# Two attention layers on one core: each job's value products moved ahead of the turn of the next job's softmax weights

### What does this kernel compute?

```python
for i in range(DEPTH):
    a = nsa_mixer(x, positions, ...) if i % 2 == 0 else moba_mixer(x, positions, ...)
    x = layer_norm(ALPHA * x + a, ln1_g[i], ln1_b[i])
    f = swiglu(x, ffn_wg[i], ffn_wu[i], ffn_wd[i])
    x = layer_norm(ALPHA * x + f, ln2_g[i], ln2_b[i])

# inside a mixer, for each head
s = jnp.einsum('bqgrd,bkgd->bgrqk', qc, kwc) * scale
p = masked_softmax(s, mw)
o_win = jnp.einsum('bgrqk,bkgd->bqgrd', p, vwc)
```

### What was edited?

In the function that issues the attention jobs on TensorE, the call that turns job i's weights moves from ahead of the value products of job i-1 to behind them. The waits of both functions go with them, and no other engine's program changes. After the loop, the value products of the last job follow its turn, as they did, now with nothing between.

```diff
--- before.py
+++ after.py
@@ -1284,7 +1284,6 @@
                         rows_by_weights(u + c, 0, 0, SUM_BANK[0][c], tiles=range(3))
                         pe.wait_ge(a_lo_ready, a0 + 4)
                         rows_by_weights(u + c, 0, 0, SUM_BANK[0][c], tiles=range(3, 4))
-                    turn_probs(j0 + i)
                     if i == 1:
 
                         pe.wait_ge(evac, NSA_CHUNKS + (MOBA_CHUNKS if j0 > 0 else 0))
@@ -1292,6 +1291,7 @@
                             pe.wait_ge(e_cmpT_ready, 1)
                     if i >= 1:
                         weigh_values(job, j0, i - 1, a0)
+                    turn_probs(j0 + i)
                 weigh_values(job, j0, jobs - 1, a0)
```

### What does the profiler show before the change?

How to read it: one execution, slowest core, us unless ns; L and a number is a source line. 1 busy time by engine, 2 the same in 40 slices (tenths; PEclk the granted TensorE clock), 3 DMA queues, 4 the chain that set the end, 5 groups by cost and what they waited for, 6 DMA issues and landing times.

```text
span 651.3 us, 8472 instructions
## 1 busy us (share of the span) xinstructions
PE 638.6 (98%) x3261; PEld 510.6 (78%) x3261; DVE 400.9 (62%) x509; ACT 309.6 (48%) x435; POOL 16.3 (3%) x56
## 2 busy tenths in 40 slices
PE   8999999999999999999999999999999999999995
PEld 6877766787888888888877887778788888888874
DVE  4884688868564454455577755787685544555437
ACT  5573588934544333334443455784363333344420
POOL 2000000001000000000000000000100000000001
PEclk9999999999999999999999999999999999999998
DMA  8983430037565454555533753323566555555301
GB/s 307 408 344 130 137 122 3 2 129 227 225 259 182 179 181 179 190 190 190 193 130 129 259 194 129 130 75 121 193 239 243 181 187 190 187 193 193 129 1 65
DMA packets 18718, 113.03 MB, mean 174 GB/s; under 512 B 2816, under 2 KB 3328, under 8 KB 6016
## 3 DMA queue, kind: packets, MB, share of 16 engines
q1 hardware_dynamic: 16528, 102.65, 43.4%
q10 hardware_dynamic: 1008, 5.77, 2.2%
q0 software_dynamic: 1152, 4.19, 2.0%
HBM read 111.56 MB, written 1.05 MB: 173 GB/s over the span
## 4 chain that ended last, share of the span: by engine, by line
PE 89%; DVE 8%; ACT 1%; DMA 1%; issue 0%; DVEq 0%; ACTq 0%
PE ps L1053 25%; PE ps L1055 25%; PE ps L1054 25%; PE ps L1232 3%; PE ps L1265 2%; DVE w_lo L693 2%; PE ps L1247 2%; PE ps L1331 2%; DVE bn L934 1%; DVE x L948 1%; PE ps L1236 1%; DVE x L929 1%; PE ps L1120 1%; PE ps L1172 1%; DVE x L956 1%; PE ps L1251 1%
## 5 line engine op out<-in xcount | busy, mean ns | idle before, releaser
L693 DVE TENSOR_TENSOR w_lo<-raw,w_hi 128x2048 fp32r<-128x2048 f32 (+2 forms) x101 | 220.1, 2185 | 102.6 <-ACT w_hi L419 102.4
L1053 PE MATMUL ps<-w_hi,a_hi 128*128 128x512 f32 x592 | 235.4, 398 | 1.2 <-DVE w_lo L693 1.1
L419 ACT ACTIVATE w_hi<-raw 128x2048 fp32r<-128x2048 f32 (+2 forms) x101 | 184.3, 1830 | 98.8 <-PE ps L1055 89.7
L1055 PE MATMUL ps<-w_hi,a_lo 128*128 128x512 f32 x592 | 231.1, 390 | 0.0
L1054 PE MATMUL ps<-w_lo,a_hi 128*128 128x512 f32 x592 | 230.8, 390 | 0.0
L1053 PEld LDWEIGHTS ps<-w_hi,a_hi 128*128 128x128 f32 x592 | 111.2, 188 | 25.1 <-DVE w_lo L693 1.8
L1055 PEld LDWEIGHTS ps<-w_hi,a_lo 128*128 128x128 f32 x592 | 111.2, 188 | 23.7
L1054 PEld LDWEIGHTS ps<-w_lo,a_hi 128*128 128x128 f32 x592 | 111.4, 188 | 21.6
L1053 PE MATMUL ps<-w_hi,h_hi 128*128 128x512 f32 x160 | 62.5, 390 | 0.0
L1055 PE MATMUL ps<-w_hi,h_lo 128*128 128x512 f32 x160 | 62.4, 390 | 0.0
L1054 PE MATMUL ps<-w_lo,h_hi 128*128 128x512 f32 x160 | 62.3, 389 | 0.0
(11 more groups left out here) (149 smaller groups left out, 466.8 us busy)
## 6 DMA issues: line engine op xcount, KB each, us to landing
raw<-stream SPq DMA_DIRECT2D x94, 1024.0 KB, 4.8
arena<-w ACTq DMA_DIRECT2D x4, 1024.0 KB, 12.8
rows<-norms POOLq DMA_DIRECT2D x8, 512.0 KB, 4.9
x_cols_raw<-x_cols SPq DMA_DIRECT2D x4, 256.0 KB, 6.4
raw<-stream SPq DMA_DIRECT2D x2, 512.0 KB, 7.5
x<-x_rows ACTq DMA_DIRECT2D x1, 1024.0 KB, 4.7
out<-x SPq DMA_DIRECT2D x3, 256.0 KB, 2.1
raw<-stream ACTq DMA_DIRECT2D x2, 256.0 KB, 4.7
```

Of the source, the lines that this page charges most:

```text
L419: return nc.scalar.activation(dst, src, ACT.Copy, scale=scale)
L693: return nc.vector.tensor_tensor(dst, a, b, ALU.subtract)
L1053: nc.tensor.matmul(dst, hi, m_hi, start=start, stop=False)
L1055: return nc.tensor.matmul(dst, lo, m_hi, start=False, stop=stop)
```

### How fast was the old version?

| | |
|---|---|
| time, median of 3 runs | 652.84 us (652.84 to 652.88) |
| profiled execution | 653.01 us, span 651.3 us |
| mean granted TensorE clock | 0.996 of full speed |
| TensorE matmul busy | 638.6 us (98%) |
| TensorE weight load busy | 510.6 us (78%) |
| VectorE busy | 400.9 us (62%) |
| ScalarE busy | 309.6 us (48%) |
| chain that ended last | TensorE 89%, VectorE 8%, ScalarE 1%, DMA 1% |

### What happened to the run time?

The kernel now needs 0.57% more time.

The changed kernel took 656.75 us (median of 4 runs, 656.55 to 656.92) against 652.86 us for the kernel before (4 runs, 652.84 to 653.26): 1.0057 of its time, 95% interval 1.0045 to 1.0069, slower by 3.9 us.

A forecast was written before the change was run, and what follows sets the result against it. The prediction took TensorE to bound the attention loop, and summed +1.8 (tile-shape changes) +1.7 (waits at the ends) -0.4 (start of the first attention) = +3.1 us, giving 655.9 us, range 654.0 to 657.2.

The forecast's parts named there:

- TensorE sets the pace in the loop: Attention loop: TensorE is busy 23.10 of 23.10 us over eight steady jobs, so only its longer work or waits count.
- An extra change of tile shape, 20 times 0.09 us, +1.8: About 18 loop jobs and the two last ones: four tile-shape changes per job instead of three, +1.8 us in all.
- The last value products wait for their copy, 0.9 and 0.8 us, +1.7: End of each attention: last value product directly follows its turn and waits for the copied weights, +1.7 us over both layers.
- The start of layer 0 gains 0.4 us: Start of first attention: first value products fill the second turn's 0.37 us wait for VectorE's scaling, -0.4 us.
- No new wait in the loop: Inside the loop: the copy, 0.9 us, still fits under the next scores, 1.2 us, adding nothing.
- The strongest way to the other side, the layer norm takes the waits up: Shape changes hide under weight loads, layer norm absorbs end waits: 652.4 us; chances given: faster 0.05, within 0.2% 0.12.

### Why was the prediction right?

The direction was right and the measured 656.75 us lies inside the range of 654.0 to 657.2; the likeliest case, 655.9, was 0.85 us low. The kernel is slower by 3.9 us mainly because TensorE makes 20 more changes of the shape of its matmul tiles, which cost some 2.2 us, and because the last value products of each attention now wait for the copy of weights that TensorE has just turned, 1.56 us of new wait. A wait in the second layer that the prediction had not seen adds 0.6 us, and a wait at the start that is gone gives back 0.5. With the order changed in the loops alone the kernel took 655.33 us, with the last step of each attention changed alone 655.26, against 653.11 for the kernel before beside them: either part alone costs about 2.2 us, and the changes of shape lie in both. That is more than the whole together, because in the second layer the whole hides a wait of the one part under a wait of the other.

By the traces the two attentions became 3.80 us longer (2.05 in layer 0, 1.75 in layer 1). The steps of the prediction, each against its part of that:

- **TensorE sets the pace in the loop.** Right. Eight jobs took 23.10 us before and 24.05 after, all of it shown as busy on TensorE. A busy share of 100% before and after hides the whole cost of the loop, because the records' ends are modelled and neighbours overlap; only the distance between starts shows it.
- **An extra change of tile shape, 20 times 0.09 us, +1.8.** Right in mechanism; the measured cost is some 2.2 us, by subtraction, and that the forecast came so near is in part luck. The price of a clean change was too low: a step that waits for nothing went from 2.63 to 2.79 us, 0.11 from the mask to the value products (0.33 us where the turn followed after 0.22) and 0.05 because the first weight load of the turn stands beside its matmul instead of 0.10 us ahead, which I had not seen. Against that, in layer 0 every other turn had come just as VectorE finished scaling and had no early weight load before either: two jobs together went from 5.77 to 6.01 us, 0.12 each. The count of 20 holds, but not where I had put them: the last step of each loop and the steps with projection rows change shape as often as before, which leaves 16 in the loops, and each end has two more, not one. With the value products put in the middle of the turn, where their copy had ended 0.7 us before, a clean step took the same 2.80 us: the cost is that of the neighbours and not of the copy. The Trainium skill, on the page TensorEngine Tiling (Array Packing), section Key Properties, says that changing the tiling mode drains the TensorE; the traces fit that, at 0.31 us from start to start across such a change against 0.22 without one.
- **The last value products wait for their copy, 0.9 and 0.8 us, +1.7.** Right in mechanism, and 1.56 us by the traces. In both layers 1.28 us pass from the turn's last pair to the product, 0.97 more than without a wait; the 0.86 us that I took counted from the start of the copy, and TensorE could have gone on 0.10 us before that. In layer 1 not 0.1 but 0.38 us of it had been waited before, so 0.59 is new. With the last step changed alone layer 0 grew by 1.27 us and layer 1 by 0.82: these waits, with the two changes of shape at each end.
- **The start of layer 0 gains 0.4 us.** Right. The second turn had come 0.76 us behind its mask, 0.54 more than without a wait; that is gone, since the first value products fill the time. Less the change of shape in that step, the opening of the layer took 10.94 us instead of 11.33.
- **No new wait in the loop.** Wrong, and the largest thing left out of the sum. I had weighed the copy, which does fit under the scores, but not the second wait inside the function that was moved: from the third job of layer 1 on, value products wait until VectorE has taken the rest (a_lo, what is left beside the rounded part) of the output of two jobs earlier out of their PSUM bank. Moved ahead of the turn, they no longer stand behind a wait for VectorE's scaling that covered it. Two of them started 0.29 us late; with VectorE taking that rest ahead of the scaling, layer 1 was 0.60 us shorter and the late starts were gone.
- **The strongest way to the other side, the layer norm takes the waits up.** Did not happen: between the end of the first attention and the loop of the second lie 279.60 us before and 279.62 after.

Put together, the forecast was +1.8 +1.7 -0.4 = +3.1 us, and the traces show +2.2 +1.56 -0.54 +0.58 = +3.8. The 2.2 is what the other parts leave of the 3.80; that no further small wait hides in it is not shown, but 20 changes at the 0.08 to 0.16 us by which the steps grew would cost 1.6 to 3.2.

### What carries over to other kernels?

Before swapping two groups of matmuls on a TensorE that is the limit, count the changes of tile shape that one step makes in each order, and price one from two distances between starts in the trace; the busy share will not show it. List every wait in the function that moves, and ask for each what stood ahead of it that had made it free. At the end of a pipeline, other work that is ready should stand between a copy and the product that needs it.

### What did the runs show of the hardware?

A change of shape costs twice: 0.09 us at the change (0.22 to 0.31 us from start to start), and the early weight load of what follows. After a 128x128 mask the load of a 128x128 turn started 0.10 us ahead of its matmul (101.63 and 101.73); after 128x64 products it started with it (108.46 and 108.47), and the turn took 0.49 us instead of 0.44. The same value products in the kernel before took 0.22 and 0.43 us behind other value products, and 0.31 and 0.49 behind a turn.

Parts of one change need not add up. With the new order in the loops alone, layer 1 ended with a wait of 0.58 us for VectorE's rests, which the whole change had covered with its wait for the copy; the two parts there cost 1.39 and 0.82 us, the whole 1.75.
